# Compact early levels of seven triangular inverses, with the late inverses' outputs moved into them

## The chip, the cores and the metric

One Trainium2 chip, all 8 of its cores. Each core runs the same program on its own 128 of the 1,024 latent tokens. The time is the device time of the slowest core in microseconds.

## The reference

The kernel computes one hybrid block for 1,024 latent and 256 context tokens of width 1,024, in float32: a modulated RMS norm, one wide projection, and three mixers side by side (bidirectional gated delta rule with 4 heads of 128, latent attention, differential attention), then an output projection. The change touches the gated delta rule alone. Cut to what matters:

```python
a_mat = jnp.where(strict, jnp.einsum('nbhik,nbhjk->nbhij', kb, kc) * dec, 0.0)
t_mat = triangular_solve(eye + a_mat, eye, left_side=True, lower=True)
u = t_mat @ (vc * bc[..., None])
w = t_mat @ (kb * eg)
```

The inverse of a unit triangular matrix is what is computed here, for chunks of 128 tokens and 4 heads at a time, forwards and backwards in one matrix where that is possible.

## The kernel before

The program has an input stage, the wide projection with the convolutions, then the inverses, then the recurrence interleaved with attention, and the output projection. All engines run in program order; the order between engines is set by semaphores that are waited for with constants. The inverses stand between the projection and the recurrence.

There are seven jobs (`JOBS`): two for the context chunks and one for the own chunk ("both": forward and backward part of one chunk), and four for the latent chunks of the others ("pair", the last with one chunk only). They run in two groups (`INVERSES`), jobs 0 to 3 and then jobs 4 to 6. A job has 4 heads, so each of its operands is 128 partitions x 512, four 128x128 matrices.

First each group is prepared. TensorE spreads the rows of the decays (`row_values`), VectorE subtracts the columns (`exponents`, L1705), ScalarE takes the exponential (L1355) and weighs odd jobs (L1360), GpSimd weighs the even ones (L2100, L2105), TensorE makes the keys' products (L901, L905), and VectorE multiplies both into `At` (L1810 to L1815). `prepare` also makes the first inverse `Q` = identity minus the part of `At` next to the diagonal (L1817, L1819), TensorE turns it (L911) and ScalarE takes it out as `P` (L1367).

Then come six levels, each of which doubles the size of the diagonal blocks that are inverted (`LEVELS`, 1, 2, 4 ... 64). At each level and for each job: GpSimd masks `P` into `M` (L2118); TensorE multiplies `At` by `M` (`by_at`, L918); VectorE masks the product into `X` (`mask_x`, L1839); `Q` is masked into `N`, by GpSimd for jobs in even places of the group (L2123) and by VectorE for odd ones (L1834); TensorE makes N'X (L930) and X'N (L937, `by_n`); VectorE subtracts them from `P` (L1848) and `Q` (L1851). At the last level, jobs of the kind "both" need `Q` alone. TensorE's order within a level is all first products, then all second ones.

A pair gives two matrices at the end: VectorE multiplies `Q` and `P` by triangles and flags (`inverses_out`, L1791 and L1794, two operations for each of the two chunks), and GpSimd adds the two results (`place_inverses`, L2087). For the two pairs of the first group (`LATE`, jobs 2 and 3) VectorE does this during the preparation of the second group, and GpSimd adds them before the first mask of that group.

PSUM has two banks for each job. The masks lie in one tile of 15 constant 128x128 matrices.

Of the kernel before, what the change touches and what calls it, by code (L numbers as in the profile page):

```python
# [9 lines left out]
ALU = mybir.AluOpType  # L10
# [22 lines left out]
H = 4  # L33
# [43 lines left out]
MASKS = ["neg_f", "neg_b"] + [f"sib{b}" for b in LEVELS] + [f"alt{b}" for b in LEVELS[1:]]  # L77
# [7 lines left out]
def hybrid_block(nc, x, halo_in, ctx_in, cols_d, const_d, masks_d, rope_d, ada_w, ada_g, gate_rows, w_in, w_uq, w_uk, w_uv, w_out,  # L85
                 out):
    es = ExitStack()
    with es:
# [39 lines left out]
        def per_head(ap):  # L128
            return ap.unsqueeze(2).broadcast_to([P, H, P])

# [144 lines left out]
        iv = [[inv_buf(b) for b in (0, 10, 20, 30)], [inv_buf(b) for b in (0, 10, 41)]]  # L275
# [5 lines left out]
        LAST_UPD = 2 * 6 * len(JOBS)  # L281

        def n_mask(g, lev, s):

            by_dve = s % 2 == 1
            count = sum(1 for gg, group in enumerate(INVERSES) for ll in range(6) for ss in range(len(group))
                        if (gg, ll, ss) <= (g, lev, s) and (ss % 2 == 1) == by_dve)
            return sm["n_dve" if by_dve else "n_pool"], count
# [18 lines left out]
        def need_state(eng, m):  # L307
# [89 lines left out]
            at_done qk_done q_step tr_mm p_done m_done n_pool n_dve x_mm xs_done pq_mm upd u_mul  # L397
# [304 lines left out]
        def _(pe):  # L702
# [186 lines left out]
            for g, group in enumerate(INVERSES):  # L889
# [18 lines left out]
                def turn_q(s, q):  # L908
                    pe.wait_ge(sm["q_step"], 2 * (q + 1))
                    for h in range(H):  # L910
                        last = tr(ps[:, 2 * s, h * P:(h + 1) * P], q_of(q)[:, h * P:(h + 1) * P], ident)  # L911
                    last.then_inc(sm["tr_mm"], 1)

                def by_at(lev, s):
                    n = inv_index(g, lev, s)
                    pe.wait_ge(sm["m_done"], n + 1)
                    for h in range(H):
                        last = mm(ps[:, 2 * s, h * P:(h + 1) * P], iv[g][s]["At"][:, h, :], iv[g][s]["M"][:, h, :],  # L918
                                  start=True, stop=True)
                    last.then_inc(sm["x_mm"], 1)  # L920

                def by_n(lev, s):
# [3 lines left out]
                    pe.wait_ge(*n_mask(g, lev, s))  # L926
                    both_ways = lev < 5 or JOBS[q][0] == "pair"
# [5 lines left out]
                    if lev == 0 and JOBS[q][1] == OWN:  # L933

                        pe.wait_ge(sm["qk_done"], 2)
# [6 lines left out]
                for s, q in enumerate(group):  # L942
                    turn_q(s, q)
                    if s >= 1:
                        by_at(0, s - 1)
                    if s >= 2:
                        by_n(0, s - 2)
                by_at(0, last_s - 1)
                by_n(0, last_s - 2)
                by_n(0, last_s - 1)  # L950
                for lev in range(1, 6):
                    for s in range(len(group)):
                        by_at(lev, s)
                    for s in range(len(group)):
# [139 lines left out]
            pe.wait_ge(sm["upd"], LAST_UPD)  # L1094
# [26 lines left out]
        def _(act):  # L1121
# [146 lines left out]
            def spread_rows(g, s):  # L1268
# [5 lines left out]
                else:  # L1274

                    act.wait_ge(sm["upd"], 2 * (inv_index(g - 1, 5, s) + 1))
# [71 lines left out]
            for g, group in enumerate(INVERSES):  # L1348
# [3 lines left out]
                for s, q in enumerate(group):  # L1352
# [3 lines left out]
                    if weighed_by_act(q):  # L1356
# [5 lines left out]
                        op.then_inc(sm["act_w"], 1)  # L1362
                for s, q in enumerate(group):
                    act.wait_ge(sm["tr_mm"], q + 1)
                    if JOBS[q][1] == OWN:
                        act.wait_ge(sm["qk_done"], 2)
                    A(iv[g][s]["P"], ps[:, 2 * s, :], ACT.Copy).then_inc(sm["p_done"], 1)  # L1367
# [71 lines left out]
        def _(dve):  # L1439
# [340 lines left out]
            def inverses_out(q):  # L1780
# [6 lines left out]
                dve.wait_ge(sm["upd"], 2 * (inv_index(g, 5, s) + 1))  # L1787
                for d, c in enumerate(JOBS[q][1:]):
                    from_q, from_p = ("df", "db") if d == 0 else ("db", "df")
# [8 lines left out]
            for g, group in enumerate(INVERSES):  # L1798
# [3 lines left out]
                def prepare(s, q):  # L1802
                    b = iv[g][s]
                    kk = [h3(ps[:, 2 * s + d, :]) for d in range(2)]
                    Qc = h3(q_of(q))
# [10 lines left out]
                    dve.wait_ge(sm["at_done"], total(n_at, q + 1))  # L1816
# [466 lines left out]
```

## Time and profile before

| | before |
|---|---|
| median of 3 runs | 680.84 us (678.74 to 722.27) |
| the profiled execution's own time | 681.14 us |
| its span, slowest core | 679.3 us |
| spans of the 8 cores | 675.5 to 679.3 us |
| mean granted TensorE clock | 0.969 to 0.975 |
| busy share of TensorE, VectorE, ScalarE, GpSimd | 90%, 55%, 26%, 27% |

The span runs from the first to the last instruction of a core; the own time of that execution is 1.8 us longer. Shares of busy time are averages over stages with different limits. A granted clock of 1.00 is 2.4 GHz, 0.50 is 1.2 GHz.

### The profile page before, as it was taken

To read this page: it belongs to the slowest core of one execution; us is meant where nothing else is said; L and a number is where in the kernel's file an instruction comes from. 1 tells how busy PE (TensorE), PEld (TensorE's weight loads), DVE (VectorE), ACT (ScalarE), POOL (GpSimd) and SP (SyncE) were. 2 spreads that over 40 slices of the span, in tenths; PEclk is the share of its full clock that TensorE was granted. 3 is DMA by queue.
4 is the path that set the end of the run, shared out by engine and by line. 5 is a ranking of instruction groups with operands and counts; after the bars stand their busy time and mean duration, and the time that the engine had idled before them with its cause. 6 is when DMAs were issued, how large, how long until landed. Compare 5 with 4: busy or idle time off the path is not lost. (4 is left out here: it accounts for less than half of the span.)

```text
span 679.3 us, 8313 instructions; the slowest of 8 cores (675.5 to 679.3 us)
## 1 busy us (share of the span) xinstructions
PE 613.0 (90%) x3384; PEld 439.5 (65%) x3384; DVE 372.6 (55%) x624; ACT 174.9 (26%) x315; POOL 180.8 (27%) x156
## 2 busy tenths in 40 slices
PE   2989999999899999999998699994699889978885
PEld 2955555555655665555567699994699666856672
DVE  2711100101416535875467998989688775467762
ACT  5512200310301344424526300012000223333320
POOL 0000004110000121220101767545778562212200
PEclk9979999999999999999999799997699999989999
DMA  8997622201562110210110000000000002243000
GB/s 260 327 331 228 209 70 62 63 30 33 137 231 62 63 45 19 62 32 31 32 56 22 1 1 1 1 1 1 0 1 2 0 1 94 88 160 94 1 1 31
DMA packets 10599, 48.96 MB, mean 72 GB/s; under 512 B 1184, under 2 KB 1568, under 8 KB 8640
## 3 DMA queue, kind: packets, MB, share of 16 engines
q1 hardware_dynamic: 10560, 48.42, 22.6%
q8 instruction: 27, 0.44, 0.3%
q14 instruction: 12, 0.10, 0.0%
HBM read 45.27 MB, written 3.15 MB: 71 GB/s over the span
## 5 line engine op out<-in xcount | busy, mean ns | idle before, releaser
L692 PE MATMUL ps<-arena 128*128 128x512 f32 (+4 forms) x768 | 236.8, 465 | 0.0
L692 PEld LDWEIGHTS ps<-arena 128*128 128x128 f32 x768 | 130.5, 190 | 97.8 <-issue 90.2
L2118 POOL TENSOR_TENSOR arena<-arena 128x512 f32<-128x512 f32 x42 | 56.7, 1360 | 30.0 <-DVE arena L1848 22.1
L1724 DVE SCALAR_TENSOR_TENSOR arena<-arena,cols 128x1312 f32<-128x1312 f32 (+1 forms) x48 | 57.0, 1188 | 1.7
L918 PE MATMUL ps<-arena 128*128 128x128 f32 x336 | 44.8, 289 | 9.0 <-POOL arena L2118 9.0
L918 PEld LDWEIGHTS ps<-arena 128*128 128x128 f32 x336 | 42.0, 203 | 10.6 <-POOL arena L2118 10.6
L2046 POOL TENSOR_TENSOR arena<-arena 128x1024 f32<-128x1024 f32 (+1 forms) x4 | 5.6, 1402 | 158.0 <-PE ps L782 158.0
L937 PE MATMUL ps<-arena 128*128 128x128 f32 x336 | 45.0, 279 | 0.0
L930 PE MATMUL ps<-arena 128*128 128x128 f32 x312 | 43.1, 282 | 0.0
L937 PEld LDWEIGHTS ps<-arena 128*128 128x128 f32 x336 | 41.6, 195 | 0.2 <-DVE arena L1839 0.2
L1574 DVE TENSOR_TENSOR arena<-ps,arena 128x512 f32<-128x512 f32 (+1 forms) x6 | 3.3, 558 | 68.6 <-PE ps L782 37.6
L683 PE MATMUL ps<-arena 128*128 128x512 f32 (+1 forms) x96 | 39.1, 561 | 1.8 <-DVE arena L1504 1.8
L930 PEld LDWEIGHTS ps<-arena 128*128 128x128 f32 x312 | 39.2, 197 | 0.8 <-DVE arena L1839 0.7
L670 PE MATMUL ps<-arena 128*128 128x128 f32 (+1 forms) x176 | 24.2, 294 | 12.6 <-DVE arena L1466 12.4
L2123 POOL TENSOR_TENSOR arena<-arena 128x512 f32<-128x512 f32 x24 | 33.7, 1404 | 0.0
L1851 DVE TENSOR_TENSOR arena<-arena,ps 128x512 f32<-128x512 f32 x42 | 28.7, 685 | 6.6 <-PE ps L937 6.6
L670 PEld LDWEIGHTS ps<-arena 128*128 128x128 f32 (+1 forms) x176 | 22.6, 204 | 14.2 <-issue 12.7
L683 PEld LDWEIGHTS ps<-arena 128*128 128x128 f32 x96 | 18.8, 202 | 19.5 <-issue 18.3
L2156 POOL TENSOR_TENSOR arena<-arena,gates 128x512 f32<-128x512 f32 x11 | 15.1, 1377 | 56.9 <-DVE arena L1888 55.0
L1848 DVE TENSOR_TENSOR arena<-arena,ps 128x512 f32<-128x512 f32 x39 | 26.7, 686 | 5.1 <-PE ps L930 4.6
L1839 DVE TENSOR_TENSOR arena<-ps,arena 128x512 f32<-128x512 f32 x42 | 26.5, 678 | 5.4 <-PE ps L918 5.4
L1247 ACT ACTIVATE arena<-ps 128x1024 f32<-128x1024 f32 x6 | 6.1, 1023 | 80.4 <-PE ps L692 53.8
(268 smaller groups left out, 871.9 us busy)
## 6 DMA issues: line engine op xcount, KB each, us to landing
arena<-in_w_in SPq DMA_DIRECT2D x30, 512.0 KB, 3.7
arena<-in_ada_w SPq DMA_DIRECT2D x8, 1024.0 KB, 26.5
arena<-in_x SPq DMA_DIRECT2D x9, 512.0 KB, 10.4
arena<-in_ada_g SPq DMA_DIRECT2D x2, 2048.0 KB, 10.7
arena<-in_w_out SPq DMA_DIRECT2D x8, 512.0 KB, 6.6
dk_spill<-arena SPq DMA_DIRECT2D x1, 1280.0 KB, 10.8
dv_spill<-arena SPq DMA_DIRECT2D x1, 1280.0 KB, 15.1
arena<-dk_spill SPq DMA_DIRECT2D x1, 1280.0 KB, 5.4
```

What stands on the lines that cost most here:

```text
L670: last = nc.tensor.matmul(ps[:, 4 + q % 4, at:at + r], xin[0:r, t, k * P:(k + 1) * P], rs_diag[0:r, t, 0:r], start=True, stop=True)
L683: last = nc.tensor.matmul(ps[:, 3 * i + bank, at:at + w], w_ring[:, i, k * P:(k + 1) * P], hT[:, k, s:s + w], start=(k == 0), stop=(k == K ...
L692: last = nc.tensor.matmul(ps[:, 3 * parity + bank, at:at + w], w_ring[:, i % W_RING, k * P:(k + 1) * P], hT[:, k, s:s + w], start=(k == 0) ...
L918: last = mm(ps[:, 2 * s, h * P:(h + 1) * P], iv[g][s]["At"][:, h, :], iv[g][s]["M"][:, h, :], start=True, stop=True)
L930: last = mm(ps[:, 2 * s, h * P:(h + 1) * P], iv[g][s]["N"][:, h, :], iv[g][s]["X"][:, h, :], start=True, stop=True)
L937: last = mm(ps[:, 2 * s + 1, h * P:(h + 1) * P], iv[g][s]["X"][:, h, :], iv[g][s]["N"][:, h, :], start=True, stop=True)
L1724: op = V.scalar_tensor_tensor(out=dst[:, 0:n], in0=src[:, j:j + n], scalar=wj, in1=dst[:, 0:n], op0=ALU.mult, op1=ALU.add)
L1839: V.tensor_tensor(iv[g][s]["X"], h3(ps[:, 2 * s, :]), heads(cst(f"sib{LEVELS[lev + 1]}")), ALU.mult).then_inc(sm["xs_done"], 1)
L1848: V.tensor_tensor(iv[g][s]["P"], iv[g][s]["P"], h3(ps[:, 2 * s, :]), ALU.subtract).then_inc(sm["upd"], 1)
L1851: V.tensor_tensor(q_of(q), q_of(q), ps[:, 2 * s + 1, :], ALU.subtract).then_inc(sm["upd"], 1 if both_ways else 2)
L2118: G.tensor_tensor(b["M"], b["P"], mask, ALU.mult).then_inc(sm["m_done"], 1)
L2123: G.tensor_tensor(b["N"], h3(q_of(q)), mask, ALU.mult).then_inc(sm["n_pool"], 1)
```

## The change

Levels 0 to 3 work within diagonal blocks of 32x32. In the changed kernel they keep `P`, `Q`, `M`, `X` and the mask of `N` compact, as 128 partitions x 128: for each head only the 32 columns of the row's own block, four heads side by side. What changes part by part:

- Before level 0, ScalarE copies the four diagonal blocks of `At` into a compact tile (four copies of 32 partitions x 128), and `first_step` on VectorE makes compact `Q` from it with two short operations and compact `P` with one transpose of 32x32 blocks. The turns of `Q` by TensorE and their evacuation by ScalarE are gone.
- GpSimd makes a block-diagonal copy of `At` in `tmp` (one 128x512 operation per job), and clears `N` at full width once per job and group.
- At levels 0 to 3 the first product has the block-diagonal `At` of a head as the stationary side, and as the moving side the compact `M` of all heads, 128 columns; a head's own 32 columns are picked out of the result by `own_columns`. GpSimd makes compact `M` and compact `N` for all jobs, and ScalarE places `N` on the diagonal of the full-width tile with four copies (`place_n`). The second product is made once, not in both directions: VectorE subtracts it from compact `P`, and a transpose gives compact `Q`.
- At level 4 (`DENSE`) GpSimd spreads `P` and `Q` to full width with the masks of `M` and `N`, for all jobs; VectorE spreads `Q` once more for the update; ScalarE takes the new `P` out of PSUM with its sign turned and puts the four compact blocks on its diagonal.
- Level 5 is as before, except that its `P` comes from ScalarE.
- `inverses_out` of the two late pairs is cut into its two chunks, and one chunk each is done at levels 0 to 3 of the second group, between VectorE's `mask_x` and its updates. GpSimd adds the first late pair after its masks of level 2, the second after those of level 3.
- The tile of masks has 14 matrices, three of which hold the compact ones.

```diff
+def first_step(s, q):
+    dve.wait_ge(sm["at_c"], q + 1)
+    V.tensor_tensor(h32(x_c(q)), h32(x_c(q)), small_cst("sib1"), ALU.mult)
+    V.tensor_tensor(h32(q_c(q)), small_cst("ident"), h32(x_c(q)), ALU.subtract)
+    V.transpose(p_c(s), q_c(q))
...
 def by_at(lev, s):
     for h in range(H):
+        if lev < DENSE:
+            last = mm(ps[:, 2 * s, h * P:(h + 1) * P], iv[g][s]["tmp"][:, h, :], m_c(q), ...)
+        else:
             last = mm(ps[:, 2 * s, h * P:(h + 1) * P], iv[g][s]["At"][:, h, :], iv[g][s]["M"][:, h, :], ...)
...
 def by_n(lev, s):
+    if lev < DENSE:
+        for h in range(H):
+            last = mm(ps[:, 2 * s, h * P:(h + 1) * P], iv[g][s]["N"][:, h, :], x_c(q), ...)
+        last.then_inc(sm["pq_mm"], 2)
+        return
...
+def place_n(lev, s):
+    act.wait_ge(sm["n_small"], small_index(g, lev, s) + 1)
+    for b in range(P // BLK):
+        rows = slice(b * BLK, (b + 1) * BLK)
+        op = A(iv[g][s]["N"][rows, :, rows], h32(n_c(q))[rows], ACT.Copy)
...
 def update(lev, s):
+    if lev < DENSE:
+        V.tensor_tensor(h32(p_c(s)), h32(p_c(s)), own_columns(s), ALU.subtract)
+        V.transpose(q_c(q), p_c(s))
+        return
...
+    if lev == DENSE:
+        for s, q in enumerate(group):
+            V.tensor_tensor(cells(h3(q_of(q))), spread(q_c(q)), cell_mask("diag32"), ALU.mult)
...
+    if g == 1 and lev < DENSE:
+        inverses_out(LATE[lev // 2], (lev % 2,))
...
 # GpSimd, masks of a level
+    if lev == 0:
+        G.tensor_tensor(b["tmp"], b["At"], heads(cst("diag32")), ALU.mult)
+    if lev < DENSE:
+        op = G.tensor_tensor(h32(m_c(q)), h32(p_c(s)), small_cst(name), ALU.mult)
+    elif lev == DENSE:
+        op = G.tensor_tensor(cells(b["M"]), spread(p_c(s)), cell_mask(name), ALU.mult)
...
-if g == 1:
-    for q in LATE:
-        place_inverses(q)
+if g == 1 and lev in (2, 3):
+    place_inverses(LATE[lev - 2])
```

## Rows read from the trace of the kernel before

**Rows 1.** Stretches of core 6: length, busy time (records) by engine, granted clock, DMA share, GB/s.

```profile
380.50:385.40 4.90, 1.47 (x8) 1.17 (x8) 4.80 (x7) 0.19 (x1) 2.86 (x2) 0.57 0.02 3
385.40:391.30 5.90, 5.88 (x28) 5.88 (x29) 5.76 (x7) 0.60 (x1) 3.44 (x2) 0.50 0.00 0
391.30:398.90 7.60, 7.60 (x69) 7.60 (x69) 6.38 (x11) 0.60 (x1) 5.64 (x5) 0.99 0.00 0
...
410.80:422.30 11.50, 11.25 (x99) 10.88 (x98) 10.42 (x15) 0.00 (x0) 7.88 (x7) 1.00 0.01 1
...
464.40:471.80 7.40, 0.02 (x1) 0.00 (x0) 7.30 (x8) 0.00 (x0) 6.06 (x5) 0.65 0.00 0
471.80:482.00 10.20, 2.26 (x9) 1.46 (x9) 10.02 (x14) 1.19 (x2) 4.68 (x4) 0.50 0.00 0
482.00:486.30 4.30, 4.30 (x20) 4.30 (x21) 0.69 (x1) 0.60 (x1) 3.05 (x3) 0.50 0.00 0
486.30:492.85 6.55, 6.55 (x58) 6.55 (x58) 4.72 (x7) 0.00 (x0) 5.59 (x5) 0.94 0.00 0
492.85:500.90 8.05, 8.05 (x75) 8.05 (x74) 6.94 (x11) 0.00 (x0) 6.36 (x5) 1.00 0.01 2
```

**Rows 2.** Groups by line of the levels, 370 to 560 us.

```profile
L2118 POOL TENSOR_TENSOR arena<-arena 128x512 f32<-128x512 f32 x42 | 56.7, 1360 | 30.0 <-DVE arena L1848 22.1 <-ACT arena L1367 7.9
...
L1851 DVE TENSOR_TENSOR arena<-arena,ps 128x512 f32<-128x512 f32 x42 | 28.7, 685 | 6.6 <-PE ps L937 6.6
...
L1834 DVE TENSOR_TENSOR arena<-arena 128x512 f32<-128x512 f32 x18 | 23.2, 1310 | 0.1
...
L1817 DVE TENSOR_TENSOR arena<-arena 128x512 f32<-128x512 f32 x7 | 7.8, 1108 | 0.2
```

**Rows 3.** Timeline of a four-job level: start, length, engine, operation, records, wait before.

```profile
407.22 0.97 PEld L930 LDWEIGHTS ps<-arena 128*128 128x128 f32 x8
...
408.11 0.97 PEld L937 LDWEIGHTS ps<-arena 128*128 128x128 f32 x8
...
413.99 0.97 PEld L918 LDWEIGHTS ps<-arena 128*128 128x128 f32 x8 [0.44 <-POOL arena L2118]
```

**Rows 4.** Timeline of the preparation and level 0 of the first group.

```profile
373.97 0.69 DVE L1815 TENSOR_TENSOR arena<-ps,arena 128x512 f32<-128x512 f32 x1
375.13 2.94 POOL L2100 TENSOR_TENSOR arena<-arena,gates 128x512 f32<-128x512 f32 x2
375.74 2.45 ACT L1360 ACTIVATE arena<-arena,gates 128x128 f32<-128x128 f32 x8
382.11 1.25 POOL L2118 TENSOR_TENSOR arena<-arena 128x512 f32<-128x512 f32 x1
382.25 1.66 DVE L1813 TENSOR_TENSOR arena<-arena 128x512 f32<-128x512 f32 x1
```

**Rows 5.** Timeline of the preparation and level 0 of the second group.

```profile
462.23 0.74 DVE L1791 SCALAR_TENSOR_TENSOR arena<-arena,cols,const 128x512 f32<-128x512 f32 x1
...
477.31 2.93 POOL L2087 TENSOR_TENSOR arena<-arena 128x512 f32<-128x512 f32 x2 [6.78 <-DVE arena L1794]
480.21 1.71 POOL L2118 TENSOR_TENSOR arena<-arena 128x512 f32<-128x512 f32 x1
481.97 1.78 PEld L918 LDWEIGHTS ps<-arena 128*128 128x128 f32 x8 [7.34 <-POOL arena L2118]
```

**Rows 6.** Groups by form, whole span: the nearest rows to the new operations.

```profile
L2068 POOL TENSOR_TENSOR arena<-arena 128x128 f32<-128x128 f32 x8 | 3.1, 398 | 71.5 <-DVE arena L1743 63.6 <-DVE arena L1737 7.9
...
L2131 POOL MEMSET arena<- 128x1024 f32 x1 | 1.0, 951 | 0.1
L2046 POOL TENSOR_TENSOR arena<-arena 128x1024 f32<-128x1024 f32 x2 | 4.7, 2348 | 124.6 <-PE ps L782 124.6
...
L1204 ACT ACTIVATE arena<-arena 128x128 f32<-128x128 f32 x8 | 2.4, 306 | 0.1
...
L1552 DVE SCALAR_TENSOR_TENSOR arena<-arena,ps 128x128 f32<-128x128 f32 x4 | 1.1, 287 | 6.1 <-ACT arena L1237 6.1
```

More of the change, by code:

```diff
@@ L280, in inv_index, with p_c, q_c @@
             return 6 * sum(len(q) for q in INVERSES[:g]) + lev * len(INVERSES[g]) + s
-        LAST_UPD = 2 * 6 * len(JOBS)
-        def n_mask(g, lev, s):
-            by_dve = s % 2 == 1
-            count = sum(1 for gg, group in enumerate(INVERSES) for ll in range(6) for ss in range(len(group))
-                        if (gg, ll, ss) <= (g, lev, s) and (ss % 2 == 1) == by_dve)
+        def p_c(s):
+            return view(51 + 0.5 * s, H * BLK)
+        def q_c(q):
+            return view(191, H * BLK) if JOBS[q][1] == OWN else view(iv_base(q) + 6, H * BLK)
@@ new lines, in own_columns, with x_c, m_c, iv_base @@
+        def own_columns(s):
+            lo, step = 2 * s * SEG, P + BLK
+            return ps.rearrange("p a b -> p (a b)")[:, lo:lo + H * step].rearrange("p (h n) -> p h n", n=step)[:, :, 0:BLK]
+        def x_c(q):
+            return q_of(q)[:, 0:P]
+        def m_c(q):
+            return q_of(q)[:, P:2 * P]
+        def iv_base(q):
+            g = 0 if q in INVERSES[0] else 1
+            return BASES[g][INVERSES[g].index(q)]
+        def updates(g, lev, s, of_p):
+            if of_p:
+                each = lambda gg, ll, ss: (2 if ll == DENSE else
+                                           1 if ll < 5 or JOBS[INVERSES[gg][ss]][0] == "pair" else 0)
+                return sum(each(gg, ll, ss) for gg, group in enumerate(INVERSES) for ll in range(6)
+                           for ss in range(len(group)) if (gg, ll, ss) <= (g, lev, s))
+            before = 7 * sum(len(q) for q in INVERSES[:g])
+            return before + (lev + (lev >= DENSE)) * len(INVERSES[g]) + s + 1
@@ L288, in n_mask @@
+        def n_mask(g, lev, s):
+            if lev < DENSE:
+                return sm["n_act"], small_index(g, lev, s) + 1
+            by_dve = n_by_dve(lev, s)
+            count = sum(1 for gg, group in enumerate(INVERSES) for ll in range(DENSE, 6) for ss in range(len(group))
+                        if (gg, ll, ss) <= (g, lev, s) and n_by_dve(ll, ss) == by_dve)
             return sm["n_dve" if by_dve else "n_pool"], count
@@ L907, in _ @@
                     last.then_inc(sm["pre_mm"], 1)
[L908 to L912, printed above, removed]
                 def by_at(lev, s):
+                    q = group[s]
                     n = inv_index(g, lev, s)
```

187 lines of the change are left out of this document (133 added, 54 removed).

## The prediction

> **What bounds the kernel now.** I read the cores first: spans of 675.5 to 679.3 us, clocks of 0.969 to 0.975, so one core stands for all; I use core 6, whose span of 679.3 belongs to an own time of 681.14 us (1.8 us lie outside the span; the median of the runs, 680.84, is 0.3 below). The chain that ended last has two pieces and names no cause, so I went to the stretches [rows 1]. The inversion runs from about 372 to 532.7 us. What the reader is to see: in levels 1 to 5 TensorE is busy for 11.25 of 11.5 us (four jobs) and for all of 8.05 us (three jobs), so these levels are bound by TensorE; in the two preparations it isn't (0.02 of 7.40 us, 2.26 of 10.20), there VectorE is (7.30 and 10.02), and the granted clock is at its lower level, 1.2 GHz. One product for four heads is eight records, and the next begins 0.89 us later [rows 3]. A level of four jobs holds 12 such quartets, 10.7 us, and passes in 11.5: the rest is chiefly a wait for GpSimd's fourth mask [rows 3].
>
> **Prices.** VectorE on 128x512: 0.68 us with PSUM, 1.31 on average without it, because such an operation takes 1.66 when GpSimd works; GpSimd takes 1.25 to 1.27 alone and 1.71 beside such a VectorE operation, 1.36 on average [rows 2, 4, 5]. For 128x128: GpSimd 0.40, ScalarE 0.31, VectorE 0.29 [rows 6]. A block transpose on VectorE has no row; bounds are 0.29 (the short operation) and 0.69 (the long one). I take 0.35, nearest to the row with as many elements. By the Trainium skill (Vector Engine (DVE) Microarchitecture Reference, 3.8) a transpose sustains one element per cycle per lane, which would put it at the lower bound; no run here shows it yet.
>
> **Compact levels 1 to 3, four jobs.** The first product keeps its price: its moving side is still 128 columns. The second is made once, not twice. So 8 quartets, 7.15 us, in place of 12. Does anything else take longer? Per job ScalarE places N with four copies, 4 x 0.31 = 1.2, 4.9 a level; VectorE has 0.29 + 0.29 + 0.35, some 4 with its waits; GpSimd 2 x 0.40, 3.2. As a chain for the first job: product 0.9, hand-over 0.3, subtraction 0.3, mask M 0.5: 2.0 us after the second products began, needed at 3.57. N is placed at about 4.2, needed at 7.15. Both fit, and I take 7.3 us a level: (11.9 - 7.3) + 2 x (11.5 - 7.3) = **13.0 us saved** (10 to 13.3).
>
> **Compact levels 1 to 3, three jobs.** 6 quartets, 5.36 us. VectorE now does two late outputs (2 x 0.7 when alone, 2 x 1.5 beside GpSimd) ahead of the first subtraction; M of job 0 is ready at 2.8 us where 2.68 is the need. I take 5.6 us, and 1.2 us once where GpSimd's two additions of the first late pair meet VectorE's: 3 x (8.05 - 5.6) - 1.2 = **6.1 saved** (3 to 7.3).
>
> **Level 4, four jobs.** Here both masks of all jobs are spread to full width by GpSimd, for the odd jobs too, whose N VectorE made before (L1834, [rows 2]). Order M0 N0 M1 N1 M2 N2 M3 N3; the first product of job 3 needs the seventh. Counted from the start of the second products of level 3: the first mask starts at 1.6, seven masks cost 7 x 1.27 and 4 x 0.45 for VectorE's four spreads of Q (which GpSimd meets as a lock), so M3 is there at 12.3. TensorE was done at 3.57 and has four quartets to do until 12.3. In a stretch with such waits the granted clock came down to 0.57, and the two fully busy stretches of 5.9 and 4.3 us that followed waiting, at 385.4 and 482.0, still have 0.50, the ones after them 0.99 and 0.94 [rows 1]. A quartet at 0.50 takes 1.8 us. I let product four and one of the eight that follow take that: 12.3 + 2 x 1.8 + 7 x 0.89 = 22.1, less 3.57, is 18.6 in place of 11.5, **7.1 lost** (5 if the clock stays, 9 if it stays low longer or the lock adds more). The Trainium skill (SBUF, SBUF: two separate sides) calls this an exclusive lock that a VectorE operation with two SBUF inputs and a GpSimd one hold in turn; the trace agrees in that VectorE's sum of 0.68 takes 1.66 us there, 1.1 of it beside GpSimd's mask [rows 4].
>
> **Level 4, three jobs.** GpSimd first waits for the second late pair's factors (VectorE, at about 2.0 us in the same count), adds them (2 x 1.27 to 1.5, 4.9), then needs five masks: 12 us. TensorE was done at 2.68. With the same clock loss the level ends at 12 + 2 x 1.8 + 5 x 0.89 = 20.1, so 17.4 for 8.1: **9.3 lost** (6.5 to 12).
>
> **Level 5.** M waits for ScalarE, which takes P out of PSUM in 0.6 and places four blocks in 1.2; 1.8 us per job is just TensorE's 1.79, and the last mask comes 1.2 us later than before: **2.5 lost** in both groups (0.5 to 3).
>
> **Level 0, group one.** It ran from 374.0 to 398.9. Gone are four transposes, their evacuation, eight long operations for Q (at 1.1 us, 8.9 of VectorE [rows 2]) and two masks of N. New are three short ones per job, but each waits for ScalarE's four block copies, which queue behind its weighing (until 378.2) [rows 4], and GpSimd first clears N (0.48, by halving the 0.95 us for twice as much, [rows 6]) and makes a block-diagonal copy of At (1.27) per job. Following VectorE: step 0 at 379.6, weigh 2 until 383.8, step 1 until 385.0, weigh 3 until 388.3, steps 2 and 3 until 391.1; GpSimd's M3 at 392.3. TensorE stands at the lower clock then, two quartets behind; its last five take until 397. **2 saved** (0 to 5).
>
> **Level 0, group two.** Before, VectorE made both late outputs and GpSimd's additions (2.93 for the second pair, ended at 480.2) stood ahead of the first mask; TensorE waited 7.34 us for it and the level ended at 492.85 [rows 5]. All that goes. Now: exponents end at 462.3, weigh 0 until 465.3, block copies 466.7, step 0 468.0; GpSimd is through its weighing at 467.9 (with the clears), block-diagonal copy 469.4, M0 469.8, then 2.1 us per job, M2 at 474.0. Three quartets at the lower clock from 469.9, then three more: 480.5. **12.3 saved** (9 to 15). The cover of the four output steps and both additions are the compact levels, priced above.
>
> **Sum.** 2 + 13.0 - 7.1 + 12.3 + 6.1 - 9.3 - 2.5 = 14.5 us; the code before and after the inversion keeps its order, and SyncE's queue waits for nothing that moved. 681.1 - 14.5 = 666.6; the 0.3 to the median taken off, **666 us**.
>
> **Rivals.**
> (a) The gaps of level 4 are small: GpSimd gets through its masks without the lock and TensorE's clock holds. Then 5 instead of 7.1 and 6.5 instead of 9.3 are lost, and level 0 saves 5 and 15: 666 - 2.1 - 2.8 - 3 - 2.7 = 655, and with the lucky bounds of all others 652. For: VectorE could be through its spreads before GpSimd needs the port much. Against: the stretch at 380.5, where TensorE waited for masks in the same way, has 0.57 [rows 1].
> (b) The compact levels are bound by short operations: some 28 hand-overs a level instead of TensorE. At 9 us in place of 7.3, and 7.5 in place of 5.6: 5 + 6 less saved, 677. For: four copies at a fixed price each. Against: ScalarE's 4.9 us leave 2 us a level.
> (c) Slower. GpSimd's masks with three free dimensions (a small tile repeated four times along the row) are not priced at 1.27. Seven and five of them stand on the path of level 4. At the price of twice the elements, 2.35, the gain falls by 12 x 1.08 = 13 us, to 680; from 2.5 us it is gone, and at 3.0 the time is 687. For: there is no row with such a pattern. Against: the mask that is repeated over the heads costs 1.36 on average, a little over half of the 2.35 for twice the elements without one [rows 2, 6], so a repeated operand seems to cost nothing.
> (d) A product does not get cheaper and the second one saved is hidden anyway: levels of 11.5 us stay. Rows 1 speak against it: there is no other engine at 11 us once VectorE's work is cut too. 680.
> (e) The short waits of the compact levels bring the clock down, and the three-job levels run at its lower level: six quartets at 1.79, 10.7 us instead of 5.6, so 666 + 3 x 5.1 = 681. For: TensorE has a third less to do while the chain per job stays. Against: with 0.25 us of waiting in each level the clock stayed at 1.00 [rows 1], and I count 0.2. The Trainium skill (TensorE: Matmul & The Clock Gate, What's actually happening) has the lower clock as the default, released by activity, a rule that speaks against a change that thins TensorE's work; by that rule, the trace agrees as far as its preparations go.
>
> **Chances.** Forecast (660 to 672) 0.52, (a) 0.20, (b) 0.14, (c) 0.08 with 0.03 beyond 694, (d) 0.02, (e) 0.04. Range: 653 to 678; outside are the lucky end of (a) and most of (c), (d) and (e). The measurement tells no change from about 2%; 2% faster is below 667.2, which is the lower 60% of the forecast's own range: faster 0.20 + 0.6 x 0.52 = **0.51**; slower **0.03**; within 2% **0.46**.
>
> **What would show it.** Right: second products of the compact levels as eight records per job; level starts 7.3 and 5.6 us apart; TensorE waits for GpSimd's spread masks for 5 us or more at level 4, with the clock at 0.5 behind them; no addition of late inverses ahead of the first mask. Wrong: GpSimd's short masks far from 0.40, its spread ones far from 1.3 to 1.7, a transpose over 0.7, ScalarE's placing over 1.8 per job, which would make it the bound of the compact levels.

## The result and the profile after

The changed kernel takes 663.15 us (median of 4 runs, 661.85 to 663.71); the ratio to before is 0.975, 95% interval [0.972, 0.979], so it is faster by 2.5%. The profiled execution has 663.59 us, a span of 661.8 us on core 3, and clocks of 0.961 to 0.968. The spans fell by 679.3 - 661.8 = 17.5 us. In some executions the cores of one die have a much lower clock and take longer; the ratios leave these out.

The stretches of core 3, one to a stage (columns as in [rows 1]): level 0, levels 1 to 3, level 4 and level 5 of the first group, the same of the second with its preparation, then all that follows the inversion.

```profile
373.63:394.87 21.24, 14.13 (x93) 13.36 (x91) 13.01 (x31) 15.41 (x47) 15.05 (x23) 0.76 0.00 1
394.87:416.31 21.44, 21.44 (x195) 21.44 (x193) 10.69 (x37) 13.31 (x44) 10.49 (x22) 1.00 0.01 1
416.31:434.66 18.35, 13.90 (x99) 13.23 (x97) 11.54 (x14) 5.80 (x16) 13.62 (x11) 0.81 0.01 1
434.66:445.36 10.70, 9.20 (x83) 9.01 (x82) 8.79 (x12) 3.94 (x10) 4.39 (x3) 1.00 0.01 2
445.36:470.93 25.57, 19.23 (x130) 18.27 (x129) 17.94 (x45) 11.76 (x32) 15.13 (x19) 0.80 0.00 1
470.93:488.55 17.62, 16.64 (x147) 16.26 (x145) 12.84 (x36) 11.05 (x36) 9.87 (x19) 1.00 0.00 1
488.55:505.30 16.75, 10.94 (x75) 10.26 (x74) 9.03 (x11) 3.98 (x11) 12.67 (x10) 0.80 0.00 1
505.30:514.98 9.68, 7.95 (x67) 7.37 (x65) 7.26 (x11) 1.50 (x5) 4.35 (x4) 1.00 0.00 0
514.98:661.80 146.82, 125.61 (x724) 93.73 (x724) 86.07 (x123) 44.26 (x82) 39.68 (x32) 0.97 0.15 55
```

The second row is what was hoped for: TensorE busy for all of 21.44 us, and no other engine above 13.31. The third and seventh are the price: TensorE busy for 13.90 of 18.35 and 10.94 of 16.75 us, at clocks of 0.81 and 0.80, while GpSimd is busy for 13.62 and 12.67. In microseconds, with the same cuts made in the trace of before (core 6):

| stage | before | after | saved | forecast |
|---|---|---|---|---|
| level 0, group one | 24.96 | 21.24 | 3.7 | 2 |
| levels 1 to 3, four jobs | 34.83 | 21.44 | 13.4 | 13.0 |
| level 4, four jobs | 11.49 | 18.35 | -6.9 | -7.1 |
| preparation and level 0, group two | 37.90 | 25.57 | 12.3 | 12.3 |
| levels 1 to 3, three jobs | 24.31 | 17.62 | 6.7 | 6.1 |
| level 4, three jobs | 8.13 | 16.75 | -8.6 | -9.3 |
| level 5, both | 18.06 | 20.38 | -2.3 | -2.5 |
| behind the inversion | 145.65 | 146.82 | -1.2 | 0 |
| ahead of it (start of level 0's weighing) | 373.97 | 373.63 | 0.3 | 0 |

The sum is 17.5 us, against 14.5 forecast. One core stands for a kernel here, and core 3 is not typical of the changed one in three rows: on its other cores the preparation and level 0 of group two take 24.5 to 24.6 us, level 4 of that group 17.5 to 17.6, and what follows the inversion 144.0 to 144.1. Before, that last row was 144.0 to 144.3 on six cores and 145.65 on the two slowest. Group by group the prices are (columns as in [rows 2]; 370 to 515 us):

```profile
L1441 ACT ACTIVATE arena<-arena 32x128 f32<-32x128 f32 x112 | 34.4, 307 | 18.3 <-POOL arena L2250 16.9
L2239 POOL TENSOR_TENSOR arena<-arena 128x128 f32<-128x128 f32 x28 | 12.9, 461 | 23.9 <-DVE arena L1953 18.4 <-DVE arena L1928 5.4
L1986 DVE TENSOR_TENSOR arena<-arena 128x512 f32<-128x512 f32 x7 | 11.2, 1662 | 0.0
L2241 POOL TENSOR_TENSOR arena<-arena 128x512 f32<-128x512 f32 x7 | 10.6, 1519 | 3.6 <-DVE arena L1953 3.6
L1955 DVE STREAM_TRANSPOSE arena<-arena 128x128 f32<-128x128 f32 x28 | 8.7, 312 | 1.0
L2215 POOL MEMSET arena<- 128x512 f32 x6 | 3.1, 524 | 8.4 <-PE ps L890 8.4
```

ScalarE's block copy (L1441) costs 0.31 us, GpSimd's short mask 0.46 where I had 0.40, the transpose 0.31 where I had 0.35, the clearing of N 0.52 where I had 0.48. GpSimd's spread masks (L2241) average 1.52: no pattern price. The weight loads show the rest: first the compact level (L985 first products, L999 second), then level 4 (L988).

```profile
402.02 3.65 PEld L985 LDWEIGHTS ps<-arena 128*128 128x128 f32 x32
...
409.16 3.65 PEld L985 LDWEIGHTS ps<-arena 128*128 128x128 f32 x32
412.74 3.65 PEld L999 LDWEIGHTS ps<-arena 128*128 128x128 f32 x32
416.31 0.97 PEld L988 LDWEIGHTS ps<-arena 128*128 128x128 f32 x8
418.08 0.97 PEld L988 LDWEIGHTS ps<-arena 128*128 128x128 f32 x8 [0.79 <-POOL arena L2241]
421.42 1.39 PEld L988 LDWEIGHTS ps<-arena 128*128 128x128 f32 x8 [2.37 <-POOL arena L2241]
424.77 1.78 PEld L988 LDWEIGHTS ps<-arena 128*128 128x128 f32 x8 [1.96 <-POOL arena L2241]
...
460.07 1.78 PEld L985 LDWEIGHTS ps<-arena 128*128 128x128 f32 x8 [5.44 <-POOL arena L2239]
...
483.19 2.75 PEld L985 LDWEIGHTS ps<-arena 128*128 128x128 f32 x24 [1.03 <-POOL arena L2239]
...
492.08 0.97 PEld L988 LDWEIGHTS ps<-arena 128*128 128x128 f32 x8 [3.46 <-POOL arena L2241]
495.42 1.78 PEld L988 LDWEIGHTS ps<-arena 128*128 128x128 f32 x8 [2.37 <-POOL arena L2241]
```

Compact levels of four jobs start 7.14 us apart, 8 quartets of 0.893, without one wait. The wait of 7.34 us ahead of the second group's first product with a mask M [rows 5] is 5.44 now, and that product comes 14.7 us after the group's first record (445.36), not 27.0 (454.95 before). At level 4 the quartets stand 3.35 us apart, two masks of 1.67, and those at 421 and 424 are stretched by the lower clock (1.39, 1.78 in place of 0.97).

### The profile page after: what moved, and what is told of

It reads as the page before. It is cut to its first block and busy times, and to the rows that moved or that the text cites. A ratio compares the mean times of both kernels' runs of the same rounds, so it can differ in the third digit from the quotient of the medians.

```text
span 661.8 us, 8007 instructions; the slowest of 8 cores (656.8 to 661.8 us)
## 1 busy us (share of the span) xinstructions
PE 591.3 (89%) x3132; PEld 418.4 (63%) x3132; DVE 322.8 (49%) x616; ACT 226.7 (34%) x483; POOL 162.2 (25%) x185
## 5 line engine op out<-in xcount | busy, mean ns | idle before, releaser
L763 PEld LDWEIGHTS ps<-arena 128*128 128x128 f32 x768 | 130.5, 190 | 97.8 <-issue 90.2
L985 PE MATMUL ps<-arena 128*128 128x128 f32 x224 | 33.6, 311 | 14.4 <-POOL arena L2239 14.3
L985 PEld LDWEIGHTS ps<-arena 128*128 128x128 f32 x224 | 30.9, 221 | 16.4 <-POOL arena L2239 16.4
L1441 ACT ACTIVATE arena<-arena 32x128 f32<-32x128 f32 x112 | 34.4, 307 | 18.3 <-POOL arena L2250 16.9
L754 PE MATMUL ps<-arena 128*128 128x512 f32 (+1 forms) x96 | 39.0, 560 | 1.8 <-DVE arena L1602 1.8
L754 PEld LDWEIGHTS ps<-arena 128*128 128x128 f32 x96 | 18.8, 202 | 19.3 <-issue 18.2
L988 PE MATMUL ps<-arena 128*128 128x128 f32 x112 | 18.7, 322 | 12.7 <-POOL arena L2241 10.3
L1497 ACT ACTIVATE arena<-ps,stat 128x1280 f32<-128x1280 f32 x12 | 15.9, 1327 | 38.8 <-DVE stat L2072 38.6
L999 PE MATMUL ps<-arena 128*128 128x128 f32 x224 | 28.3, 286 | 0.0
L999 PEld LDWEIGHTS ps<-arena 128*128 128x128 f32 x224 | 27.7, 204 | 0.0
L1269 ACT ACTIVATE arena<-ps 128x512 f32<-128x512 f32 (+2 forms) x24 | 11.3, 508 | 43.2 <-PE ps L933 43.1
L2072 DVE TENSOR_REDUCE stat<-ps 128x1 f32<-128x1280 f32 x12 | 17.9, 1490 | 15.8 <-PE ps L1112 11.1
L988 PEld LDWEIGHTS ps<-arena 128*128 128x128 f32 x112 | 16.3, 226 | 14.6 <-POOL arena L2241 11.6
L1112 PE MATMUL ps<-arena 128*128 128x512 f32 (+1 forms) x48 | 19.9, 554 | 3.4 <-ACT arena L1497 3.4
## 6 DMA issues: line engine op xcount, KB each, us to landing
dv_spill<-arena SPq DMA_DIRECT2D x1, 1280.0 KB, 14.7
```

The lines of the kernel that those rows point to most:

```text
L754: last = nc.tensor.matmul(ps[:, 3 * i + bank, at:at + w], w_ring[:, i, k * P:(k + 1) * P], hT[:, k, s:s + w], start=(k == 0), stop=(k == K ...
L763: last = nc.tensor.matmul(ps[:, 3 * parity + bank, at:at + w], w_ring[:, i % W_RING, k * P:(k + 1) * P], hT[:, k, s:s + w], start=(k == 0) ...
L985: last = mm(ps[:, 2 * s, h * P:(h + 1) * P], iv[g][s]["tmp"][:, h, :], m_c(q), start=True, stop=True)
L999: last = mm(ps[:, 2 * s, h * P:(h + 1) * P], iv[g][s]["N"][:, h, :], x_c(q), start=True, stop=True)
L1112: last = mm(ps[:, 2 + s // SEG, 0:w], dq_wide[:, g, :], dk2[:, g // 4, s:s + w], start=True, stop=True)
L1441: op = A(iv[g][s]["N"][rows, :, rows], h32(n_c(q))[rows], ACT.Copy)
```

## The experiments

Theory: the gain is the second product saved and the late outputs moved under the compact levels; what is lost again lies at level 4, in GpSimd's order of masks, VectorE's spreads beside them, and the clock that falls in the waits. Rivals: the gain comes from one of the two halves alone; the masks are dear in themselves. The length of a level is measured as in the table, on the slowest core of the kernel's profile unless another is named.

**late_outputs_back.** The late move alone is undone:

```
+                if g == 1:
+                    inverses_out(LATE[0])
                 for s, q in enumerate(group):
+                    if (g, s) == (1, 2):
+                        inverses_out(LATE[1])
                     weigh(s, q)
...
+                if g == 1:
+                    for q in LATE:
+                        place_inverses(q)
                 for lev in range(6):
```

> The changed kernel with the outputs of the two late pairs back where they were before: VectorE makes them in the second group's preparation, GpSimd adds them ahead of the first mask. My account: level 0 of the second group becomes 8 to 10 us longer (some 5 us of late outputs in VectorE's chain, GpSimd's first mask behind the second addition), and the levels give back about 5 us (2.5 at level 4, where the second addition stands before the masks, 1 for the first addition, 1 for VectorE's operations), so 3 to 5 us slower than the changed kernel's 663, 666 to 668. Rival, the work is only displaced: within 1 us of 663. Rival, the moved outputs are the whole gain and the compact levels give none: 678 or more.

Measured: 669.88 us (669.11 to 670.37), ratio 0.983 [0.981, 0.985]: 6.7 us over the changed kernel by the medians, 5.4 by the ratios. I had expected 3 to 5. The inversion ends 4.7 us later on the mean of the cores and 7.1 later on the slowest one. Its GpSimd, and TensorE's first product of level 0 in group two:

```profile
466.69 2.49 POOL L2207 TENSOR_TENSOR arena<-arena 128x512 f32<-128x512 f32 x2 [3.88 <-DVE arena L1895]
...
470.41 0.50 POOL L2242 TENSOR_TENSOR arena<-arena 128x128 f32<-128x128 f32 x1
...
470.95 1.78 PEld L985 LDWEIGHTS ps<-arena 128*128 128x128 f32 x8 [14.46 <-POOL arena L2242]
```

The additions (x2) stand ahead of the first mask again, and TensorE waits 14.46 us for that mask instead of 5.44. Preparation and level 0 take 33.9 us for 25.6; some of it comes back, since the levels without late work have no waits (levels 1 to 3 take 16.1 us for 17.6, level 4 takes 15.6 for 16.8).

**late_outputs_alone.** The kernel before, with only the late move:

```
                mask_x(0, last_s - 1)
+               if g == 1:
+                   inverses_out(LATE[0], (0,))
...
+                   if g == 1 and lev < 4:
+                       inverses_out(LATE[lev // 2], (lev % 2,))
```

> The kernel before with one part of the change alone: outputs of the two late pairs at levels 0 to 3 of the second group, GpSimd's additions after its masks of levels 2 and 3; nothing compact. My account: the second group's level 0 ends 7 to 9 us earlier, since 6.8 us of VectorE and the additions go from its chain; but in these levels VectorE is busy for 6.9 of 8.05 us and GpSimd for 6.4, so 1.4 to 3 us more per level make VectorE the bound and the additions delay two first masks: 4 to 7 us back, 1 to 5 us less than before in all, 676 to 680. Rival, the levels hide it whole and the compact form is not needed for this gain: 671 to 673. Rival, it is displaced one for one: within 1 us of before.

Measured: 681.0 us (679.84 to 681.73, ten runs), ratio 1.001 [1.000, 1.002]: no gain, where I had expected 676 to 680; the rival, one for one, is what happened. Its first product with a mask, the first two levels behind level 0 as stretches, and one first mask of GpSimd with the product that waits for its second:

```profile
471.70 1.78 PEld L918 LDWEIGHTS ps<-arena 128*128 128x128 f32 x8 [0.41 <-POOL arena L2117]
```

```profile
486.60:495.90 9.30, 8.83 (x72) 8.26 (x72) 9.09 (x14) 0.00 (x0) 6.64 (x6) 1.00 0.01 2
495.90:504.30 8.40, 7.72 (x65) 7.34 (x65) 7.32 (x10) 0.00 (x0) 7.17 (x6) 1.00 0.00 0
```

```profile
492.15 1.28 POOL L2117 TENSOR_TENSOR arena<-arena 128x512 f32<-128x512 f32 x1 [2.66 <-DVE arena L1850]
...
495.95 0.97 PEld L918 LDWEIGHTS ps<-arena 128*128 128x128 f32 x8 [0.61 <-POOL arena L2117]
```

The first product with a mask comes 10.3 us earlier than in [rows 5], level 1 starts at 485.20 for 492.85, and yet the inversion ends at 534.19 for 533.65. The levels of before have VectorE at 6.94 of 8.05 us [rows 1]; with the late steps it is busy for 9.09 of 9.30, so its subtraction from `P` (L1850) comes late, GpSimd's first mask waits 2.66 us for it, and TensorE waits for GpSimd's masks in turn. Levels 1 to 3 take 30.3 us for 24.3 and level 4 takes 10.4 for 8.1: the gain is displaced one for one. The move paid only under the compact levels, where VectorE has room (12.84 of 17.62 us). The two halves aren't additive: undoing the move costs 5 to 7 us, doing it alone gives nothing.

**second_product_back.** Levels 1 to 3 make a second product that nobody reads:

```
+                        if lev > 0:
+                            for h in range(H):
+                                last = mm(ps[:, 2 * s + 1, h * P:(h + 1) * P], iv[g][s]["N"][:, h, :], x_c(q), ...)
```

> The changed kernel with a second set of four products per job at levels 1 to 3, equal to the first and written to the job's other bank, which nobody reads there. My account: TensorE bounds the compact levels, so each quartet costs its full 0.89 us: 12 in the first group and 9 in the second, 18.7 us less the waits that the second group has in these levels (1.4 us), so 17 to 19 us more, 680 to 682. Rival, another engine is close to being the bound and the saved product was half hidden: 5 to 12 us more.

Measured: 675.93 and 676.71 us, ratio 0.993 [0.990, 0.996], 13 us over the changed kernel, between my 17 to 19 and the rival's 5 to 12.

```profile
400.27 0.97 PEld L999 LDWEIGHTS ps<-arena 128*128 128x128 f32 x8
401.17 0.97 PEld L1003 LDWEIGHTS ps<-arena 128*128 128x128 f32 x8
```

Each quartet put back costs its 0.89: levels 1 to 3 take 32.16 us for 21.44, that is 10.7 = 12 x 0.893. In group two the same levels take 7.0 more, not 9 x 0.893 = 8.0, as they had waits to fill. Level 4 then gives back 0.9 us in group one and 1.9 in group two, since its masks start earlier against TensorE. That, which I had left out, and the code behind the inversion, which takes 144.1 us here and 146.8 on the changed kernel's slowest core, keep the total under my range. The compact levels are bound by TensorE: rival (b) is out.

**second_addition_later, m_masks_first, spreads_after_x.** Three mends of level 4, each alone. The first moves the second late addition behind level 4's masks:

```
-                    if g == 1 and lev in (2, 3):
-                        place_inverses(LATE[lev - 2])
+                    if g == 1 and lev in (2, 4):
+                        place_inverses(LATE[lev // 2 - 1])
```

The second lets GpSimd form all M of level 4 before all N:

```
+                    if lev == DENSE:
+                        for s, q in enumerate(group):
+                            pool.wait_ge(sm["p_upd"], p_updates(g, lev - 1, s))
+                            G.tensor_tensor(cells(iv[g][s]["M"]), spread(p_c(s)), ...)
+                        for s, q in enumerate(group):
+                            pool.wait_ge(sm["q_upd"], q_updates(g, lev - 1, s))
+                            G.tensor_tensor(cells(iv[g][s]["N"]), spread(q_c(q)), ...)
```

The third puts VectorE's four spreads of Q behind its masks of X (and ScalarE's copy of P behind the spread, since it overwrites compact Q):

```
                     for s in range(last_s):
                         mask_x(lev, s)
+                    if lev == DENSE:
+                        for s, q in enumerate(group):
+                            dve.wait_ge(sm["q_upd"], q_updates(g, lev - 1, s))
+                            V.tensor_tensor(cells(h3(q_of(q))), spread(q_c(q)), cell_mask("diag32"), ALU.mult)
```

> The changed kernel with one step moved: GpSimd adds the second late pair after its masks of level 4, not before them. My account: the addition stood on the path of level 4, so its first mask starts at about 487.5 instead of 490.3 us and the level is 2.5 to 2.8 us shorter; the additions themselves then lie in GpSimd's wait of 4 us before level 5, and nothing comes back: 660.5. Rival, the masks of level 4 are not what TensorE waits for there: no change, 663.

> The changed kernel with GpSimd's order at level 4 altered: the masks M of all jobs, then the masks N of all jobs, in place of M and N in turn. My account says that order, not GpSimd's sum, makes the gap: the fourth M is the fourth operation instead of the seventh, so TensorE's fourth product starts about 4 us earlier in the first group, the third one 2.5 us earlier in the second; N of the first job is then the next one waited for, so I expect 3.5 to 4.5 and 2 to 3 us less, 656 to 658. Rival, the sum of GpSimd's work bounds the level whatever the order: under 1 us. Rival, the clock is what costs: then the level shortens by what is above plus 1 to 2 us, as the clock would no longer fall.

> The changed kernel with VectorE's spreads of Q at level 4 after its masks of X, not before them, and ScalarE waiting for the spread before it takes P out. It was 6.4 us of VectorE ahead of the masks of X that bounded the run with M first. My account: GpSimd's masks, 1.71 us beside the spreads, fall to 1.23 to 1.27, so the last product of the first kind starts 1.5 to 2 us earlier in the first group and 1 to 1.5 in the second: 660 to 661. Rival, the port costs nothing on the path: 663. Rival, the spreads now delay P and the updates: 664 to 667.

Measured, in this order: 663.29 us, 0.973 [0.971, 0.975]; 659.34, 660.07 and 668.96 us, the last with two cores at a clock of 0.93, 0.973 [0.960, 0.986]; 659.78 us, 0.970 [0.968, 0.971].

The first shortened level 4 of group two by 2.0 us (14.7 for 16.75, and for 17.5 on most other cores, as expected) and the whole by nothing that shows. The inversion ends 1.7 us earlier on the mean of the cores, but what follows takes 146.8 to 147.0 us on seven of them, for 144.0 on seven of the changed kernel's.

The second took some 3.5 us off by its first two times, where I had expected 5 to 7. Level 4 of group two is 13.5 us for 16.75, more than expected; that of group one is 17.9 for 18.35, where I had expected 3.5 to 4.5 less, as there the wait only moved.

The third took 3.4 us off by the medians, 2 to 3 expected. GpSimd's eight masks of group one are all at 1.27 or 1.28 us, so the 1.71 beside VectorE's spreads were on the path: level 4 is 14.7 to 16.3 us in group one and 15.8 to 16.1 in group two.

VectorE and TensorE of m_masks_first:

```profile
419.04 6.42 DVE L1986 TENSOR_TENSOR arena<-arena 128x512 f32<-128x512 f32 x4
...
421.62 0.97 PEld L988 LDWEIGHTS ps<-arena 128*128 128x128 f32 x8 [0.69 <-POOL arena L2233]
...
425.38 2.47 DVE L1945 TENSOR_TENSOR arena<-ps,arena 128x512 f32<-128x512 f32 x4
...
426.12 1.78 PEld L1006 LDWEIGHTS ps<-arena 128*128 128x128 f32 x8 [3.52 <-DVE arena L1945]
```

The fourth product is issued at 421.62, but X is masked only behind the four spreads, 6.42 us long: a wait of 3.52 us that GpSimd's order had covered.

**filled_gap.** TensorE fills two of level 4's waits in group one with products of two constants:

```
+                        if lev == DENSE and g == 0 and s in (1, 2):
+                            for h in range(2 * H):
+                                mm(ps[:, 2 * s + 1, ...], ident, cst("triu"), start=True, stop=True)
```

> The changed kernel with two quartets of products of constants (into banks that nobody reads) after TensorE's second and third first products of level 4 in the first group, so that it works through the waits. Nothing else is earlier or later by it. My account, in which the clock's fall in this gap costs 1.5 to 3 us: products four and the next ones take 0.89 instead of 1.8 us, the level is 1.5 to 2.5 us shorter: 661 to 661.5, clock of the first 5 us after the gap at 1.00. Rival, the clock does not depend on that: the level stays 18.3 to 19 us long, 663. Rival, the fillers delay the fourth product: up to 1 us more.

Measured: 662.78 us, 0.974 [0.971, 0.976]. The fourth product of level 4 on core 0:

```profile
424.12 0.97 PEld L988 LDWEIGHTS ps<-arena 128*128 128x128 f32 x8 [0.59 <-POOL arena L2245]
```

It comes 8.5 us after the level's start, as in the changed kernel (424.77 less 416.31), and takes 0.97 us for 1.78. Level 4 takes 16.5 us on all cores, against 18.35 to 19.1, though no mask comes earlier: the lower clock cost some 2.4 us there. The whole moved by 0.4 us, inside the intervals, where I had expected 1.5 to 2. The end of the inversion came 1.9 us earlier on the mean of the cores, but what follows took 145.2 to 146.8 us, against 144.0 on seven of the eight cores of the changed kernel and 146.8 on its slowest. Stretches of that tail, changed kernel, core 0 and core 3:

```profile
560.00:590.00 30.00, 26.15 (x177) 21.50 (x176) 18.09 (x24) 9.91 (x19) 5.64 (x5) 1.00 0.39 140
...
620.00:640.00 20.00, 17.78 (x132) 15.35 (x132) 13.65 (x25) 6.19 (x18) 1.27 (x1) 1.00 0.00 1
```

```profile
560.00:590.00 30.00, 26.57 (x168) 21.52 (x168) 17.86 (x24) 8.79 (x17) 5.86 (x5) 0.94 0.39 140
...
620.00:640.00 20.00, 17.63 (x134) 16.64 (x135) 12.88 (x23) 7.26 (x18) 2.30 (x2) 0.92 0.00 1
```

In the same stretches of nearly the same work the clock is 1.00 on one core and 0.94 and 0.92 on the other. What decides which core gets it isn't settled.

**three_mends.** All three edits above together, nothing else.

> The changed kernel with the three moves together: GpSimd's M masks first at level 4, VectorE's spreads of Q behind its masks of X, and the second late addition after the masks of level 4. Each alone leaves the next thing late; together they should remove the gap: level 4 of the first group ends 5 to 7 us earlier, that of the second 6 to 7.5, and level 5 gives 1 to 2 us back as VectorE's updates are later: 651 to 654. Rival, the moves shift one wait to the other and add up to no more than the single ones (1 + 2 + 3): 657 to 659.

Measured: 659.37 us, 0.969 [0.967, 0.970], 3.8 us off the changed kernel and no better than the second or the third alone; the rival's 657 to 659, not my 651 to 654. The eight quartets behind level 4's first products now follow at 0.89, and its 11.4 us in group one are those of before; but level 5 takes 13.6 us (15.4 on the slowest core) for 10.7, and 13.1 for 9.7 in group two. What follows the inversion takes 146.8 to 147.0 us on seven cores, some 2 us more than in the changed kernel on the mean of all eight. VectorE, GpSimd and TensorE of its slowest core:

```profile
420.69 6.18 DVE L1991 TENSOR_TENSOR arena<-arena 128x512 f32<-128x512 f32 x4
426.80 2.47 DVE L1965 TENSOR_TENSOR arena<-arena,ps 128x512 f32<-128x512 f32 x4
...
427.55 1.28 POOL L2269 TENSOR_TENSOR arena<-arena 128x512 f32<-128x512 f32 x1 [1.22 <-DVE arena L1965]
428.78 2.94 POOL L2256 TENSOR_TENSOR arena<-arena 128x512 f32<-128x512 f32 x2
...
430.10 0.97 PEld L988 LDWEIGHTS ps<-arena 128*128 128x128 f32 x8 [1.81 <-POOL arena L2256]
```

The spreads have moved ahead of the updates of Q; GpSimd's N of job 0 at level 5 (L2269) waits for the first update, and M of job 1 (L2256) is queued behind it. Two causes are left: GpSimd's order, or the late updates.

**level_five_m_first, spread_by_scalar.** The first, on top of three_mends, widens GpSimd's new order to level 5 (`if lev >= DENSE` in place of `if lev == DENSE`, with level 5's own tiles); the second takes the spread of Q from VectorE to ScalarE:

```
+                for s, q in enumerate(group):
+                    act.wait_ge(sm["q_upd"], q_updates(g, DENSE - 1, s))
+                    for b in range(P // BLK):
+                        cc = slice(b * BLK, (b + 1) * BLK)
+                        op = A(h3(q_of(q))[:, :, cc], h32(q_c(q)), ACT.Copy,
+                               scale=cst("diag32")[:, b * BLK:b * BLK + 1])
+                    op.then_inc(sm["q_spr"], 1)
```

> As three_mends, and GpSimd writes level 5's four (three) masked M ahead of its masked N too. In three_mends level 5 took 15.4 and 14.2 us, against 10.7 and 9.7 in the changed kernel, because GpSimd stood in N of job 0, which waits for VectorE's update behind four spreads of Q (6.2 us), with M of jobs 1 to 3 behind it. Theory (the order on GpSimd alone cost it): level 5 falls to 11 to 12 and 10 to 11, the whole to 652 to 655. Rival (VectorE's spreads themselves are on the path: the updates of Q end 6 us late whatever GpSimd does): the N of job 0 still comes 6 us late, level 5 falls by 1 to 2 us a group, the whole is 656 to 658.

> As level_five_m_first, and the spread of Q over the full tile at level 4 leaves VectorE: ScalarE writes it in four copies a job, one for each block of 32 columns, each scaled by a column of ones and zeros over the rows, while VectorE and GpSimd form the level's masks. At 0.31 us a short copy that is 1.2 us a job, 5.0 and 3.7 us a group, in ScalarE's idle time ahead of its copies of P. Theory (level 4 lost its time to GpSimd's order and to VectorE's four spreads): level 4 stays at 11 to 12 and 10 to 11 us, level 5 falls to 9.5 to 10.5 and 8.5 to 9.5, and the whole to 647 to 650. Rival (a spread is on the path wherever it stands, ScalarE's copies of P come late by it and level 5 waits for them): level 5 keeps 12 to 13 us, the whole is 653 to 656.

Measured: 652.54 us, 0.958 [0.956, 0.960]; and 649.82 us, 0.953 [0.951, 0.955]. Level 5 goes from 13.6 and 13.1 to 10.8 and 10.6, then to 10.2 and 9.7; level 4 of group two from 12.0 to 12.0, then to 10.7. GpSimd's order had cost most of it. (The expectation's 14.2 us for level 5 of group two in three_mends is 13.1 in the trace.) Both times lie in the range of their theory. Of the 2.7 us between the two, not all is the spread: behind the inversion level_five_m_first takes 145.7 to 145.9 us on its cores, spread_by_scalar 144.0 to 144.1. In spread_by_scalar ScalarE and GpSimd at level 4 read:

```profile
416.15 4.79 ACT L1461 ACTIVATE arena<-arena 128x128 f32<-128x128 f32 x16 [1.41 <-DVE arena L1963]
```

```profile
415.85 4.97 POOL L2237 TENSOR_TENSOR arena<-arena 128x512 f32<-128x512 f32 x4 [3.60 <-DVE arena L1961]
420.77 4.96 POOL L2246 TENSOR_TENSOR arena<-arena 128x512 f32<-128x512 f32 x4
```

Sixteen copies take 4.79 us, 0.30 each, beside GpSimd's masks, and each of these costs 1.24, beside VectorE operations that read PSUM or have one input, none with two inputs in SBUF.

**spread_by_scalar_filled.** As the last, with seven quartets of constants in TensorE's waits of level 0, in both groups:

```
+                    if s < 3:
+                        filler((4, 2, 1)[s])
                     by_at(0, s)
```

> As spread_by_scalar, and TensorE makes products of two constants into a bank that nobody reads where it waits at level 0: four quartets ahead of the first masked X, two ahead of the second, one ahead of the third, in both groups. Theory (the lower clock that TensorE is given in the gaps of the preparation and of level 0 costs time in the levels that follow): the granted clock holds through levels 0 and 1, and the whole is 1 to 3 us less than spread_by_scalar. Rival (as in filled_gap, what a stage gains by the clock the stages behind the inversion give back, or the fillers take as long as the wait they cover): the whole is within 1 us of spread_by_scalar, or up to 2 us above it.

Measured: 647.33 us, 0.950 [0.947, 0.953]. The same two stretches of core 4, without and with the fillers:

```profile
373.00:389.00 16.00, 8.93 (x56) 8.15 (x55) 11.29 (x26) 11.98 (x37) 12.10 (x17) 0.74 0.00 1
389.00:395.00 6.00, 6.00 (x33) 6.00 (x33) 1.37 (x6) 3.96 (x13) 2.60 (x5) 0.56 0.00 0
```

```profile
373.00:389.00 16.00, 13.32 (x115) 12.74 (x114) 11.06 (x24) 11.93 (x36) 12.09 (x17) 1.00 0.00 1
389.00:395.00 6.00, 5.83 (x53) 5.64 (x52) 3.01 (x11) 5.19 (x17) 4.55 (x11) 1.00 0.01 3
```

Without, TensorE is busy for all of 6.00 us after its waits and issues 33 products at a clock of 0.56; with fillers it issues 53 at 1.00. Level 4 of the first group starts at 413.6 to 415.5 us for 414.8 to 417.9 (1.5 us earlier on the mean of the cores), and the inversion ends 2.6 us earlier. The medians differ by 2.5 us; the two ratios' intervals still overlap. This is the fastest kernel of the study, 16 us below the changed one.

## Why the prediction came out as it did

The forecast was 666 us, the measured time 663.15, inside the case I gave most (660 to 672). That it is on the faster side of the 2% is partly luck: the forecast itself stood at 2.2%, I gave that side 0.51, and the 3.0 us that carried it clear are mostly the level 0 that I had wrong (1.7) and the two compact stages (1.0). By its steps:

- **Compact levels 1 to 3, four jobs.** 13.0 forecast, 13.4 measured. I allowed 7.3 us a level, they take 7.15: even the 0.15 us of waiting wasn't there. second_product_back confirms the mechanism quartet by quartet.
- **Three jobs.** 6.1 forecast, 6.7 measured. The levels start 5.8, 6.5 and 5.4 us apart; level 3 has the wait of 1.03 us for GpSimd behind its first addition that I had priced at 1.2.
- **Level 4, four jobs.** -7.1 forecast, -6.9 measured (-7.4 to -7.6 on the other cores). Counted from 412.74, the first mask starts at 1.6 us, as forecast; the fourth product's M is there at 12.0, forecast 12.3; the level ends at 21.9, forecast 22.1. The 4 x 0.45 for VectorE's spreads is there as GpSimd's 1.71 for 1.27. filled_gap gives the clock's part as 2.4 us; I had used 2 x 0.9.
- **Level 4, three jobs.** -9.3 forecast, -8.6 measured on core 3 and -9.4 on most others. The wait for the second late pair stands where I put it; without that pair ahead (second_addition_later) the level is 2.0 us shorter than on core 3 and 2.8 shorter than on most cores.
- **Level 5.** -2.5 forecast, -2.3 measured, 1.0 in group one and 1.3 in group two.
- **Level 0, group two.** 12.3 forecast and, on core 3, measured; the equal figures are luck, as seven cores take 24.5 to 24.6 us there and save about one more. That the late move is its cause shows in late_outputs_back; that the cover of the compact levels is needed, in late_outputs_alone. Counted from the group's row values (445.36 after, 454.95 before) the first product with a mask comes at 14.7 us, forecast 14.9.
- **Level 0, group one: the step that missed.** 2 forecast, 3.7 measured. I had VectorE's steps end at 391.1, job 3's masked M at 392.3 and TensorE two quartets behind it, so that five were left, until 397. VectorE's last step ends at 389.0 and that M is there at 390.2, 2.1 us earlier: the chain through VectorE was priced too long. TensorE, still at the lower clock, issues the second product of job 0 at 389.71 and job 3's first one at 391.30; four quartets are left, 0.89 each, until 394.87. So the term was mis-sized by where that product starts (1.0 us) and by one quartet (0.9). What the lower clock still costs in the two levels 0 together, spread_by_scalar_filled gives as 2.6 us.
- **The code behind the inversion.** 0 forecast, 1.2 lost on the slowest core, and none or a gain on the others. I had put this term at nothing because the order of that code is unchanged; its order is, its clock is not. It is also the term that took the gain of second_addition_later and most of that of filled_gap.

Of the rivals, (a) asked for level 4's gaps to be small: they are not. (b) is refuted by the 7.15 us a level, (c) by masks of 1.25 to 1.27 us where GpSimd works alone, (d) by second_product_back, (e) by the clock of 1.00 in levels 1 to 3 of both groups. On (e) the Trainium skill (TensorE: Matmul & The Clock Gate, What's actually happening) has full speed as something that activity releases; the trace agrees where waits are long, 0.56 in the busy 6.00 us behind those of level 0, and the compact levels, whose waits are of 0.33 and 1.03 us, kept 1.00.

## What to carry over

When a change cuts one engine's work in a stage, put there the work that a neighbouring stage waits for, and only then: the same move gave nothing while VectorE was full, and 5 to 7 us once it had room. Where a stage gets a new queue of masks, order every engine of it by who is needed first, the next stage's engines too; three mends together gained no more than one of them, 3.8 us, until the last queue, level 5's, was put in order, and then 6.8 us came at once. Gains of 1 to 2 us in one stage should be looked for at the end of the span, not in the stage: what follows may run at another clock.

## What the runs showed of the hardware

- **Short operations of VectorE beside GpSimd.** In the changed kernel's second group:

```profile
456.81 1.06 DVE L1923 TENSOR_TENSOR arena<-arena 128x128 f32<-128x128 f32 x1 [0.73 <-ACT arena L1448]
457.90 1.24 DVE L1925 TENSOR_TENSOR arena<-arena 128x128 f32<-128x128 f32 x1
```

  And in spread_by_scalar, beside GpSimd's four masks from 415.85 to 420.82:

```profile
418.49 0.31 DVE L1963 STREAM_TRANSPOSE arena<-arena 128x128 f32<-128x128 f32 x1
```

  Operations of 0.27 to 0.29 us with both inputs in SBUF take 1.06 and 1.24 while GpSimd has its 128x512 ones (456.45 for 1.27 us, 457.67 for 1.31), about the rest of GpSimd's instruction; a transpose, with one input, keeps 0.31. The Trainium skill (SBUF — State Buffer, SBUF: two separate sides) has the shared ports as a lock held for a whole instruction; by that rule a short operation can lose several times its own length, and the trace agrees with 0.8 to 0.95 us lost on 0.29.
- **The transpose.** 128x128 in 32x32 blocks takes 0.31 us, as much as an ordinary short operation.
- **A repeated operand.** A spread mask, whose small tile is read four times along the row, costs GpSimd 1.25 to 1.27 us, the plain one's price (1.25 to 1.27 before).
- **The tail.** The code that takes 144.0 us at a clock of 1.00 takes 145.2 to 147.0 on cores whose granted clock dips to 0.91 to 0.94 in parts of it, on one core in one kernel and on all eight in another.
